# WKV chunks on both diagonals of the array: U, Y and x in the opposite partition half, crossing and staying products alternating, banks laid out anew

## Chip, core and metric

One core of one Trainium2 chip runs the whole program in one launch. The metric is the time of one execution in microseconds (us), the median of several runs. TensorE is called PE here, VectorE DVE, ScalarE ACT, GpSimd POOL, and SyncE SP.

## What is computed

The reference is one inference step of a two-layer decoder for 512 prompt tokens and 8 sample tokens: layer 0 mixes a pooling branch with sparse attention, layer 1 is RWKV-7 time mixing, and each layer ends in an MLP and a per-layer embedding. The change lies in the recurrence of layer 1 over the prompt, 16 heads of 64:

```python
def wkv7_scan(s0, r, w, k, v, kk, a):
    def step(S, inp):
        r_t, w_t, k_t, v_t, kk_t, a_t = inp
        sa = jnp.einsum('nhij,nhj->nhi', S, -kk_t)
        S = S * w_t[:, :, None, :] + sa[..., None] * (kk_t * a_t)[:, :, None, :] + v_t[..., None] * k_t[:, :, None, :]
        return S, jnp.einsum('nhij,nhj->nhi', S, r_t)
```

The kernel does not step through 512 tokens. It takes 8 chunks of 64 tokens and does each with matrix products: the scores G of a chunk (four 64x64 blocks for each head), the inverse of a unit triangular 64x64 matrix by doubling (T and U, block sizes 1, 2, 4, ... 32: six levels), then x, SA, the outputs o and the new state S.

## The kernel before

**Layout.** The function `chunks` (line 1603 on) does this stage. The 16 heads lie as 8 blocks n (KC) of two heads; one head of a block is in partitions 0 to 63, the other in 64 to 127. `half_rows` (L1648) runs over these two halves. A 64x64 product whose operands lie in partitions r and whose result goes to partitions r of a PSUM bank uses one quadrant of the 128x128 array: rows r, columns r. In the kernel before, every product of the stage keeps its half, so the quadrants (0,0) and (64,64) are used and the other two are not. In what follows a product that keeps its half is *staying*, one whose result goes to the other half is *crossing*. Each fp32 product is two PE instruction pairs (a weight load and a matmul each), which the profile counts singly.

**Work of a chunk on PE.** `scores` (L1682, four groups q of 8 products, 128 columns), `turn` (L1692, three transposes j of V and of the two tilde matrices, 16 products each, 64 columns), for each level lv `times_t` (L1705, 16 products of 32 columns; PSUM to Y) and, from level 1 on, `t_times` (L1722, 32 products of 32 columns, at the last level 16), then `x_part` (L1735, L1737: 32), `sa_part` (L1747: 16), `o_part` (L1756 to L1761: 48), `s_part` (L1770, L1772: 32), 64 columns each. A level is a chain over the engines: `times_t`, ACT's `y_copy` (L1836), `t_times`, DVE's `tu` (L1957, at the last level L1960). POOL masks G for each level (XL, L1877) two levels ahead.

**Order.** PE's order is written out by hand (the loop over c and lv, L1789 on): chunk c's levels are interleaved with x, SA, o and s of chunk c-1 (levels 0 to 2) and with the scores and turns of chunk c+1 (levels 3 to 5). So PE has 16 to 48 other products between `times_t` and `t_times` of a level and again between `t_times` and the next level. Each engine runs its own list in order. DVE's list in the loop: `tu` of the level, then at level 1 `tilde_sources(c+1)` (L1907, L1908), at level 2 `tilde_targets(c+1)` (L1915 to L1919), at level 3 `new_state(c-1)` (L1968, L1970) and the masks q = 0 and 1 of chunk c+1 (L1924), at level 4 the masks 2 and 3, and at the end `decays(c+2)` (L1897 to L1899, a scan). ACT's: `y_copy` of each level, `xc`, `sac`, `oc` (L1841, L1845, L1849) at levels 0 to 2, and at the end `copies(c+1)` (L1831, the three turned matrices) and then `exps(c+2)` (L1822, L1823), which wait for the scan.

**Banks.** `G_BANK = (2, 3, 6, 7)` holds scores and turns, banks 0 and 1 hold Y, T and U of the two halves hf of the blocks, 4 holds x and o, 5 holds SA and s.

Of the kernel before, what the change touches and what calls it, by code (L numbers as in the profile page):

```python
# [17 lines left out]
ALU = mybir.AluOpType  # L18
ACT = mybir.ActivationFunctionType
# [113 lines left out]
def build(nc, a, o):  # L133

    with ExitStack() as top:
# [1468 lines left out]
        def chunks(R, K, V, L, A, N_):  # L1604
# [5 lines left out]
            with ExitStack() as ctx:  # L1610
# [29 lines left out]
                         "tu_ready uf_ready y_zero xl_ready x_done x_ready sa_done sa_ready o_done s_done s_ready o_read")  # L1640
                (ls_ready, ep_done, em_done, til_ready, g_done, g_ready, tm_done, tm_ready, y_done, y_ready, tu_done,
                 tu_ready, uf_ready, y_zero, xl_ready, x_done, x_ready, sa_done, sa_ready, o_done, s_done, s_ready, o_read) = \
# [5 lines left out]
                half_rows = [(p, slice(64 * p, 64 * p + 64)) for p in range(2)]  # L1648

# [5 lines left out]
                with nc.Block(no_gpsimd_drain=True) as block:  # L1655
# [10 lines left out]
                    G_BANK = (2, 3, 6, 7)  # L1666

                    @block.tensor
                    def _(pe):
                        pe.wait_ge(stage_in, landed)  # L1670

                        def scores(c, q):

                            pe.wait_ge(til_ready, c + 1)
                            if c and q < 3:
                                pe.wait_ge(tm_ready, 3 * (c - 1) + q + 1)
                            elif c:
                                pe.wait_ge(g_ready, 4 * c)
                            for n in range(4):
                                for p, r in half_rows:  # L1680
                                    nn = q % 2 * 4 + n
                                    mm = pe.matmul(P[r, G_BANK[q], n * 128:n * 128 + 128], BK[r, q // 2, nn, :],  # L1682
                                                   AR[r, c % 2, nn, :, :].rearrange("p a t -> p (a t)"),
                                                   start=True, stop=True)
                            mm.then_inc(g_done, 1)

                        def turn(c, j):
                            pe.wait_ge(g_ready, 4 * c + j + 1)
                            for n in range(KC):
                                for p, r in half_rows:  # L1690
                                    x = V[r, n, c * CH:(c + 1) * CH] if j == 0 else BK[r, j - 1, n, :]
                                    mm = pe.matmul(P[r, G_BANK[j], n * CH:(n + 1) * CH], x, ident2[r, :],  # L1692
                                                   start=True, stop=True)
                            mm.then_inc(tm_done, 1)

                        def times_t(c, lv):

                            pe.wait_ge(xl_ready, c * (LEV + 1) + lv + 1)
                            for hf in range(2):
                                if c or lv:  # L1700
                                    pe.wait_ge(tu_ready, tu_no(c, lv, hf) - 2)
                                for n in range(4):
                                    for p, r in half_rows:
                                        t = blocks(Tm(hf)[r, n, :] if lv else ident2[r, :], lv, 0)
                                        mm = pe.matmul(compact(P[r, hf, n * 32:n * 32 + 32], lv),  # L1705
                                                       XL[r, (c * (LEV + 1) + lv) % 2, 4 * hf + n, :], t,
                                                       start=True, stop=True)
                                mm.then_inc(y_done, 1)

                        def t_times(c, lv):  # L1710

                            for hf in range(2):
                                pe.wait_ge(y_ready, y_no(c, lv, hf))
                                for which in range(2):
                                    if which == 0 and lv == LEV:
                                        continue
                                    for n in range(4):
                                        for p, r in half_rows:
                                            u, y = Um(hf)[r, n, :], Y[r, lv - 1, hf, n, :]
                                            w, x = (u, blocks(y, lv, 0)) if which == 0 else (y, blocks(u, lv, 1))  # L1720
                                            at = 128 + 128 * which + 32 * n
                                            mm = pe.matmul(compact(P[r, hf, at:at + 32], lv), w, x,  # L1722
                                                           start=True, stop=True)
                                mm.then_inc(tu_done, 1)

                        def x_part(c):
# [5 lines left out]
                            for n in range(KC):  # L1732
                                at = slice(n * CH, (n + 1) * CH)
                                for p, r in half_rows:
                                    pe.matmul(P[r, 4, at], AR[r, c % 2, n, 0, :], S[r, n, :], start=True, stop=False)  # L1735
                                for p, r in half_rows:
                                    mm = pe.matmul(P[r, 4, at], G[r, c % 2, 1, n, 0, :], tm[r, c % 2, 0, n, :],  # L1737
                                                   start=False, stop=True)
                            mm.then_inc(x_done, 1)

                        def sa_part(c):
                            pe.wait_ge(tu_ready, tu_no(c, LEV, 1))
                            pe.wait_ge(uf_ready, c + 1)
                            pe.wait_ge(x_ready, c + 1)
                            for n in range(KC):
                                for p, r in half_rows:
                                    mm = pe.matmul(P[r, 5, n * CH:(n + 1) * CH], Uf[r, n, :], X[r, n, :],  # L1747
                                                   start=True, stop=True)
                            mm.then_inc(sa_done, 1)

                        def o_part(c, hf):
                            pe.wait_ge(sa_ready, c + 1)
                            for n in range(4 * hf, 4 * hf + 4):
                                at = slice(n * CH, (n + 1) * CH)
                                for p, r in half_rows:
                                    pe.matmul(P[r, 4, at], S[r, n, :], AR[r, c % 2, n, 1, :], start=True, stop=False)  # L1756
                                for p, r in half_rows:
                                    pe.matmul(P[r, 4, at], SA[r, n, :], G[r, c % 2, 0, n, 1, :],
                                              start=False, stop=False)
                                for p, r in half_rows:  # L1760
                                    mm = pe.matmul(P[r, 4, at], tm[r, c % 2, 0, n, :], G[r, c % 2, 1, n, 1, :],  # L1761
                                                   start=False, stop=True)
                            if hf:
                                mm.then_inc(o_done, 1)

                        def s_part(c):
                            for n in range(KC):
                                at = slice(n * CH, (n + 1) * CH)
                                for p, r in half_rows:
                                    pe.matmul(P[r, 5, at], tm[r, c % 2, 1, n, :], SA[r, n, :], start=True, stop=False)  # L1770
                                for p, r in half_rows:
                                    mm = pe.matmul(P[r, 5, at], tm[r, c % 2, 2, n, :], tm[r, c % 2, 0, n, :],  # L1772
                                                   start=False, stop=True)
                            mm.then_inc(s_done, 1)

                        for q in range(4):
                            scores(0, q)
                        for j in range(3):  # L1780
                            turn(0, j)
                        for c in range(NCH + 1):
                            before, after = c > 0, c + 1 < NCH
                            for lv in range(LEV + 1):
                                if c < NCH:
                                    times_t(c, lv)
                                if before and lv == 0:
                                    x_part(c - 1)
# [550 lines left out]
```

## Time and profile before

| | us |
|---|---|
| median of 3 runs (2502.41 to 2506.9) | 2502.58 |
| the profiled execution, own time | 2507.0 |
| its span | 2504.8 |
| the stage changed: first scores to last product | 1610.9 to 1850.7 |
| one chunk in it (two like instructions of chunks c and c+1) | 28.2 |

Over the span PE is busy 88%, its weight loads 79%, DVE 36%, ACT 24%, POOL 25%. These are means over stages with different limits; the stage's own windows are among the rows below. A matmul's length in the profile is modelled and matmuls overlap, so pace is read from start to start.

### The profile page before, as it was taken

To read this page: it belongs to the slowest core of one execution; us is meant where nothing else is said; L and a number is where in the kernel's file an instruction comes from. 1 tells how busy PE (TensorE), PEld (TensorE's weight loads), DVE (VectorE), ACT (ScalarE), POOL (GpSimd) and SP (SyncE) were. 2 spreads that over 40 slices of the span, in tenths; PEclk is the share of its full clock that TensorE was granted. 3 is DMA by queue.
4 is the path that set the end of the run, shared out by engine and by line. 5 is a ranking of instruction groups with operands and counts; after the bars stand their busy time and mean duration, and the time that the engine had idled before them with its cause. 6 is when DMAs were issued, how large, how long until landed. Compare 5 with 4: busy or idle time off the path is not lost. (4 is left out here: it accounts for less than half of the span.)

```text
span 2504.8 us, 49861 instructions
## 1 busy us (share of the span) xinstructions
PE 2201.3 (88%) x22599; PEld 1969.6 (79%) x22599; DVE 892.9 (36%) x1325; ACT 609.7 (24%) x960; POOL 631.7 (25%) x236
## 2 busy tenths in 40 slices
PE   6985997579997999999969888699975589999998
PEld 6974866465666999999967776499952389999998
DVE  2013000125665440142354221555638954203233
ACT  3220000004343432232322222122210133213321
POOL 2300000000001343434321222233335134343432
PEclk9976899776888999999988887699987789999999
DMA  4107472630001222232220210000021022322220
GB/s 162 51 1 259 128 219 88 208 147 1 1 1 34 85 95 100 85 102 85 85 85 17 68 35 12 10 4 4 4 91 42 0 85 93 102 85 97 90 85 35
DMA packets 88814, 186.53 MB, mean 74 GB/s; under 512 B 7256, under 2 KB 66528, under 8 KB 74524
## 3 DMA queue, kind: packets, MB, share of 16 engines
q1 hardware_dynamic: 82844, 174.96, 20.9%
q10 hardware_dynamic: 5760, 8.39, 1.0%
q8 instruction: 178, 2.92, 0.5%
q14 instruction: 32, 0.26, 0.0%
HBM read 167.08 MB, written 16.25 MB: 73 GB/s over the span
## 5 line engine op out<-in xcount | busy, mean ns | idle before, releaser
L257 POOL TENSOR_TENSOR ws_t<-ring,ws_t 128x2048 fp32r<-128x2048 f32 x82 | 377.3, 4602 | 1255.6 <-ACT ws_t L251 1255.6
L234 PE MATMUL P<-hidh,ws_t 128*128 128x260 f32 x2688 | 440.0, 285 | 24.8 <-DVE hidl L270 24.8
L234 PE MATMUL P<-uh,ws_t 128*128 128x260 f32 x2560 | 416.8, 284 | 6.5 <-DVE ul L326 6.5
L234 PEld LDWEIGHTS P<-hidh,ws_t 128*128 128x128 f32 x2688 | 375.0, 191 | 26.2 <-issue 21.7
L234 PEld LDWEIGHTS P<-uh,ws_t 128*128 128x128 f32 x2560 | 353.8, 189 | 7.8 <-DVE ul L326 7.3
L234 PE MATMUL P<-hidl,ws_t 128*128 128x260 f32 x1344 | 273.3, 285 | 0.0
L234 PE MATMUL P<-ul,ws_t 128*128 128x260 f32 x1280 | 258.0, 283 | 0.0
L251 ACT ACTIVATE ws_t<-ring 128x2048 fp32r<-128x2048 f32 x82 | 156.6, 1910 | 293.9 <-PE P L234 286.4
L234 PEld LDWEIGHTS P<-hidl,ws_t 128*128 128x128 f32 x1344 | 209.9, 191 | 0.0
L234 PEld LDWEIGHTS P<-ul,ws_t 128*128 128x128 f32 x1280 | 197.2, 189 | 0.0
L234 PE MATMUL P<-xmh,ws_mix 128*128 128x260 f32 x768 | 143.8, 307 | 26.5 <-DVE xml L270 26.5
L473 DVE TENSOR_TENSOR h<-h,P 128x520 f32<-128x520 f32 x48 | 33.4, 696 | 341.3 <-PE P L234 341.3
L234 PEld LDWEIGHTS P<-xmh,ws_mix 128*128 128x128 f32 x768 | 118.9, 208 | 33.5 <-issue 18.2
L494 DVE SCALAR_TENSOR_TENSOR act<-P,rstd 128x520 f32<-128x520 f32 x64 | 44.8, 700 | 213.6 <-PE P L234 212.2
L234 PE MATMUL P<-xh_in,ws_in 128*128 128x260 f32 x640 | 105.1, 286 | 8.0 <-DVE xl_in L270 8.0
L1877 POOL TENSOR_TENSOR ring<-G,level 128x512 f32<-128x512 f32 x48 | 69.6, 1450 | 141.6 <-DVE ring L1957 90.5
L270 DVE TENSOR_TENSOR hidl<-sqr,hidh 128x520 fp32r<-128x520 f32 x64 | 101.3, 1582 | 4.1 <-ACT hidh L266 4.1
L257 POOL TENSOR_TENSOR ws_mix<-ring,ws_mix 128x2048 fp32r<-128x2048 f32 x12 | 54.7, 4564 | 188.0 <-ACT ws_mix L251 188.0
L234 PEld LDWEIGHTS P<-xh_in,ws_in 128*128 128x128 f32 x640 | 89.6, 192 | 8.6 <-issue 8.1
L445 ACT ACTIVATE sqr<-act 128x520 f32<-128x520 f32 x64 | 40.8, 638 | 217.8 <-DVE act L494 217.8
L234 PE MATMUL P<-xml,ws_mix 128*128 128x260 f32 x384 | 83.7, 302 | 0.0
L1280 ACT ACTIVATE S_<-S_,st_ 128x128 f32<-128x128 f32 (+3 forms) x96 | 53.1, 553 | 123.4 <-DVE st_ L1344 123.4
(337 smaller groups left out, 3369.1 us busy)
## 6 DMA issues: line engine op xcount, KB each, us to landing
ring<-in_weights SPq DMA_DIRECT2D x104, 1024.0 KB, 4.9
ring<-in_rows SPq DMA_DIRECT2D x32, 384.0 KB, 4.5
raw<-in_rows SPq DMA_DIRECT2D x32, 384.0 KB, 4.9
cw<-in_cmp_w SPq DMA_DIRECT2D x1, 4096.0 KB
vs<-in_cv_slc ACTq DMA_DIRECT2D x32, 128.0 KB, 2.8
vs<-in_cv_slc SPq DMA_DIRECT2D x32, 128.0 KB, 2.8
out_kv<-Z SPq DMA_DIRECT2D x1, 3120.0 KB, 11.1
full<-in_win_k SPq DMA_DIRECT2D x12, 256.0 KB, 5.0
```

What stands on the lines that cost most here:

```text
L234: mm = pe.matmul(P[:, n // 2 % 2 * 4 + 2 * m + hf, 0:HT], w, xs[:, i * nk + k, hf * HT:(hf + 1) * HT], start=first_k and w is wh and xs is xh,
L251: act.activation(ws[:, u % 2, 0, :], ring[:, u % RING, :], ACT.Copy).then_inc(whead_ready, 1)
L257: pool.tensor_tensor(ws[:, u % 2, 1, :], ring[:, u % RING, :], ws[:, u % 2, 0, :].bitcast(F32), ALU.subtract).then_inc(wsplit_ready, 1)
L270: dve.tensor_tensor(dst, src, xh.bitcast(F32), ALU.subtract).then_inc(xsplit_ready, 1)
L445: act.activation(sqr[:, m % 2, :], act_[:, m % 2, :], ACT.Square).then_inc(hid_squared, 1)
L473: dve.tensor_tensor(hv, hv, tile(t + m), ALU.add).then_inc(tile_free, 1)
L494: dve.scalar_tensor_tensor(out=halves(act_[:, m % 2, :]), in0=tile(t + m), scalar=0.0, in1=halves(rstd[:, :]), op0=ALU.max, op1=ALU.mult)\
L1280: mm = act.activation(S[:, u % SB, b, 0:n], S[:, u % SB, b, 0:n], ACT.Exp, bias=st[:, u % SB, b:b + 1], accum_out=st[:, u % SB, 2 + b:3 + b])
L1877: pool.tensor_tensor(XL[:, e % 2, :, :], G[:, c % 2, 0, :, 0, :], level[:, lv, :].unsqueeze(1).to_broadcast([128, KC, CH]), ALU.mult).then ...
```

## The change

All of it is in `chunks`.

- U, Y and x are kept in the other partition half than their head. So `times_t` from level 1 on, the first U, the new T of a level, x and SA become crossing products; the new U of a level (both operands in the other half), scores, turns, o and s stay.
- Level 0: `first_t` and `first_u` (16 products each) take the place of `times_t(c, 0)`; the turns 0 and 1 of the same chunk are issued among them, turn 2 among the products of SA. Before, the three turns stood at level 5 of the chunk before.
- `times_t` of levels 1 and 2 alternates with the first halves of o and s, that of levels 3 and 4 with scores 0 and 2; the rest of o, of s and scores 1 and 3 stand behind the level's products. x is computed with the new U of level 5 instead of at level 0 of the next chunk.
- Banks: hf 0 has 0 (Y and T) and 1 (U), hf 1 has 6 and 7; `G_BANK = (2, 3, 2, 3)`, so scores 2 and 3 wait for the masks 0 and 1.
- POOL fills the identity parts of T and U (four copies for each chunk); DVE's `tu_first` shrinks from six instructions to two.
- ACT: `copies(c)` moves behind `exps(c+1)` to the start of chunk c, turn 2's copy behind `sac(c-1)`; `xc(c)` moves to the end of chunk c.

```diff
-                    G_BANK = (2, 3, 6, 7)
+                    G_BANK = (2, 3, 2, 3)
+                        def wait_for_scores(c, q):
+                            pe.wait_ge(til_ready, c + 1)
+                            if q < 2 and c:
+                                pe.wait_ge(tm_ready, 3 * c)
+                            elif q >= 2:
+                                pe.wait_ge(g_ready, 4 * c + q - 1)
...
+                        def new_t(lv, hf, n, r, rx):
+                            u, y = Um(hf)[rx, n, :], Y[rx, lv - 1, hf, n, :]
+                            return pe.matmul(compact(P[r, 6 * hf, 128 + 32 * n:160 + 32 * n], lv), u, blocks(y, lv, 0),
...
+                        def level_0(c):
+                            wait_for_times(c, 0)
+                            for hf in range(2):
+                                wait_for_tu(c, 0, hf)
+                                pe.wait_ge(g_ready, 4 * c + hf + 3)
+                                for n in range(4):
+                                    for r, rx in row_pairs:
+                                        first_u(c, hf, n, r, rx)
+                                        turned(c, hf, 2 * n, r)
+                                    for r, rx in row_pairs:
+                                        mt = first_t(c, hf, n, r)
+                                        mm = turned(c, hf, 2 * n + 1, r)
...
+                        def sa_and_turn(c):
+                            if c:
+                                wait_for_sa(c - 1)
+                            if c < NCH:
+                                pe.wait_ge(tm_ready, 3 * c + 1)
                             for n in range(KC):
+                                for r, rx in row_pairs:
+                                    if c:
+                                        ms = sa_part(n, r, rx)
+                                    if c < NCH:
+                                        mm = turned(c, 2, n, r)
...
+                            if live:
+                                wait_for_times(c, 1)
+                            if before:
+                                pe.wait_ge(sa_ready, c)
...
+                            for lv in (3, 4):
+                                q = 2 * (lv - 3)
+                                if live:
+                                    wait_for_times(c, lv)
+                                    if after:
+                                        wait_for_scores(c + 1, q)
+                                    for hf in range(2):
+                                        wait_for_tu(c, lv, hf)
+                                        for n in range(4):
+                                            for r, rx in row_pairs:
+                                                mt = times_t(c, lv, hf, n, r, rx)
+                                                if after and n % 2:
+                                                    mm = score(c + 1, q, 2 * hf + n // 2, r)
...
+                                    products(c, lv)
+                                if after:
+                                    scores(c + 1, q + 1)
...
-                        copies(0)
                         for c in range(NCH + 1):
-                            for lv in range(LEV + 1):
+                            if c < NCH:
+                                copies(c, (0, 1))
+                            if c:
+                                sac(c - 1)
+                            if c < NCH:
+                                copies(c, (2,))
+                            for lv in range(1, LEV + 1):
...
+                            if c < NCH:
+                                xc(c)
                             if c + 2 < NCH:
                                 exps(c + 2)
...
+                                if lv == 0:
+                                    if c:
+                                        pool.wait_ge(tu_ready, tu_no(c - 1, LEV, 1))
+                                        pool.wait_ge(uf_ready, c)
+                                    for hf in range(2):
+                                        pool.tensor_copy(Tm(hf)[:, :, 1::2],
+                                                         ident2[:, 1::2].unsqueeze(1).to_broadcast([128, 4, 32]))
+                                        pool.tensor_copy(Um(hf)[:, :, 0::2],
```

## Rows read from the trace of the kernel before

**Rows 1.** Busy time, granted clock by stretch: from:to, length, engines' busy us (count), PEclk.

```profile
1628.70:1638.80 10.10, 9.29 (x136) 9.29 (x138) 2.83 (x5) 0.55 (x2) 1.44 (x2) 0.50 0.01 2
...
1640.00:1800.00 160.00, 159.10 (x5113) 158.43 (x5110) 94.72 (x170) 43.56 (x104) 52.34 (x40) 1.00 0.02 4
```

**Rows 2.** PE in time order, one chunk: start, us, instructions; [idle before <-releaser].

```profile
1678.17 1.07 PE L1705 MATMUL P<-ring 64*64 64x32 f32 x32
1679.13 1.15 PE L1747 MATMUL P<-rstd,ring 64*64 64x64 f32 x32
1680.08 0.64 PE L1722 MATMUL P<-Y,ring 64*64 64x32 f32 x16
...
1690.67 1.09 PE L1682 MATMUL P<-AR,BK 64*64 64x128 f32 x16 [0.15 <-DVEq L1919]
```

**Rows 3.** PE in time order, other stages with small tiles.

```profile
390.23 0.59 PE L847 MATMUL P<-full,Z 128*64 128x512 f32 x1
390.29 0.59 PE L847 MATMUL P<-raw,Z 128*64 128x512 f32 x1
390.66 0.59 PE L847 MATMUL P<-full,Z 128*64 128x512 f32 x1
...
406.43 7.35 PE L866 MATMUL P<-Z,cw 64*64 64x62 f32 x256
...
431.72 0.67 PE L899 MATMUL P<-ident,full 128*32 128x128 f32 x16 [2.02 <-ACT VCt L911]
...
471.77 1.05 PE L1045 MATMUL P<-vs,PT 128*3 128x64 f32 x16
```

**Rows 4.** DVE in time order: a tilde step, then new state and scan.

```profile
1701.87 0.29 DVE L1960 TENSOR_TENSOR ring<-ring,P 128x128 f32<-128x128 f32 x1 [0.18 <-PE P L1722]
...
1715.93 0.42 DVE L1957 TENSOR_TENSOR ring<-ring,P 128x256 f32<-128x256 f32 x1 [0.46 <-PE P L1722]
...
1716.94 1.79 DVE L1918 TENSOR_TENSOR AR<-full,E 128x512 f32<-128x512 f32 x1
...
1721.82 0.42 DVE L1957 TENSOR_TENSOR ring<-ring,P 128x256 f32<-128x256 f32 x1 [0.51 <-PE P L1722]
1722.16 0.68 DVE L1968 TENSOR_TENSOR S<-S,P 128x512 f32<-128x512 f32 x1
1722.87 1.30 DVE L1970 TENSOR_TENSOR S<-S,Eend 128x512 f32<-128x512 f32 x1
1724.10 1.27 DVE L1924 TENSOR_TENSOR G<-P,tri 128x512 f32<-128x512 f32 x2
...
1730.04 0.29 DVE L1960 TENSOR_TENSOR ring<-ring,P 128x128 f32<-128x128 f32 x1 [0.18 <-PE P L1722]
```

**Rows 5.** ACT, DVE and POOL in time order, round the scan and the copies.

```profile
1605.55 1.24 DVE L1899 TENSOR_TENSOR_SCAN E<-restart,E 128x520 f32<-128x520 f32 x1
...
1698.68 0.40 POOL L1884 COPY ring<-ring 128x256 f32<-128x256 f32 x1 [3.23 <-DVE ring L1957]
...
1730.85 2.22 DVE L1899 TENSOR_TENSOR_SCAN E<-restart,E 128x520 f32<-128x520 f32 x1
...
1731.93 0.60 ACT L1831 ACTIVATE ring<-P 128x512 f32<-128x512 f32 x1 [0.34 <-PE P L1692]
1733.10 0.64 ACT L1822 ACTIVATE E<-E 128x520 f32<-128x520 f32 x1 [0.57 <-DVE E L1899]
...
1843.18 0.33 PE L1756 MATMUL P<-AR,S 64*64 64x64 f32 x4 [0.75 <-ACT SA L1845]
```

**Rows 6.** PE in time order: first matmul after an idle stretch, in brackets.

```profile
774.87 1.11 PE L1234 MATMUL P<-ident,S_ 128*128 128x128 f32 x6 [2.06 <-ACT PT_ L1291]
...
1224.81 0.51 PE L234 MATMUL P<-uh,ws_t 128*128 128x260 f32 x2 [2.94 <-DVE ul L326]
```

**Rows 7.** Busy time and granted clock of the stretches right after these.

```profile
775.30:778.70 3.40, 3.40 (x17) 2.74 (x15) 1.42 (x6) 0.98 (x2) 0.00 (x0) 0.50 0.02 5
...
1225.90:1229.20 3.30, 3.11 (x11) 2.81 (x11) 1.97 (x4) 0.00 (x0) 0.00 (x0) 0.50 0.70 283
```

More of the change, by code:

```diff
@@ L1648, in chunks @@
                 half_rows = [(p, slice(64 * p, 64 * p + 64)) for p in range(2)]
+                row_pairs = [(slice(64 * p, 64 * p + 64), slice(64 * (1 - p), 64 * (1 - p) + 64)) for p in range(2)]
                 blocks = lambda x, lv, odd: x.rearrange("p (m two w) -> p m two w", two=2, w=1 << lv)[:, :, odd, :]
@@ L1687, in turn @@
[L1687 to L1694, printed above, removed]
@@ L1696, in times_t @@
-                        def times_t(c, lv):
-                            pe.wait_ge(xl_ready, c * (LEV + 1) + lv + 1)
[L1699 to L1724, printed above, removed]
@@ L1726, in x_part, with score @@
-                        def x_part(c):
+                        at = lambda n: slice(n * CH, (n + 1) * CH)
+                        def wait_for_scores(c, q):
[4 more added lines that the diff above has]
+                                pe.wait_ge(g_ready, 4 * c + q - 1)
+                        def score(c, q, n, r):
+                            nn = q % 2 * 4 + n
+                            return pe.matmul(P[r, G_BANK[q], n * 128:n * 128 + 128], BK[r, q // 2, nn, :],
+                                             AR[r, c % 2, nn, :, :].rearrange("p a t -> p (a t)"), start=True, stop=True)
@@ new lines, in scores, with turned @@
+                        def scores(c, q):
+                            wait_for_scores(c, q)
+                            for n in range(4):
+                                for r, _ in row_pairs:
+                                    mm = score(c, q, n, r)
+                            mm.then_inc(g_done, 1)
+                        def turned(c, j, n, r):
+                            x = V[r, n, c * CH:(c + 1) * CH] if j == 0 else BK[r, j - 1, n, :]
+                            return pe.matmul(P[r, G_BANK[j], at(n)], x, ident2[r, :], start=True, stop=True)
@@ new lines, in wait_for_times, with wait_for_tu, times_t @@
+                        def wait_for_times(c, lv):
+                            pe.wait_ge(xl_ready, c * (LEV + 1) + lv + 1)
+                        def wait_for_tu(c, lv, hf):
+                            if c or lv:
+                                pe.wait_ge(tu_ready, tu_no(c, lv, hf) - 2)
+                        def times_t(c, lv, hf, n, r, rx):
+                            return pe.matmul(compact(P[rx, 6 * hf, n * 32:n * 32 + 32], lv),
+                                             XL[r, (c * (LEV + 1) + lv) % 2, 4 * hf + n, :],
+                                             blocks(Tm(hf)[r, n, :], lv, 0), start=True, stop=True)
@@ new lines, in first_t, with first_u @@
+                        def first_t(c, hf, n, r):
+                            return pe.matmul(P[r, 6 * hf, 128 + n * 32:160 + n * 32],
+                                             XL[r, c * (LEV + 1) % 2, 4 * hf + n, :], ident2[r, 0::2],
+                                             start=True, stop=True)
+                        def first_u(c, hf, n, r, rx):
+                            x = XL[r, c * (LEV + 1) % 2, 4 * hf + n, 1::2]
+                            return pe.matmul(P[rx, 6 * hf + 1, 128 + n * 32:160 + n * 32], ident2[r, :], x,
+                                             start=True, stop=True)
@@ L1731, in x_part, with x_from_s, x_from_v, wait_for_sa @@
                                 pe.wait_ge(o_read, c)
[L1732 to L1741, printed above, removed]
+                        def x_from_s(c, n, r, rx):
+                            pe.matmul(P[rx, 4, at(n)], AR[r, c % 2, n, 0, :], S[r, n, :], start=True, stop=False)
+                        def x_from_v(c, n, r, rx):
+                            return pe.matmul(P[rx, 4, at(n)], G[r, c % 2, 1, n, 0, :], tm[r, c % 2, 0, n, :],
+                                             start=False, stop=True)
+                        def wait_for_sa(c):
                             pe.wait_ge(tu_ready, tu_no(c, LEV, 1))
@@ L1766, in s_part, with sa_part @@
[L1766 to L1774, printed above, removed]
+                        def sa_part(n, r, rx):
+                            return pe.matmul(P[r, 5, at(n)], Uf[rx, n, :], X[rx, n, :], start=True, stop=True)
@@ new lines, in o_from_s, with o_from_sa, o_from_v @@
+                        def o_from_s(c, n, r):
+                            pe.matmul(P[r, 4, at(n)], S[r, n, :], AR[r, c % 2, n, 1, :], start=True, stop=False)
+                        def o_from_sa(c, n, r):
+                            pe.matmul(P[r, 4, at(n)], SA[r, n, :], G[r, c % 2, 0, n, 1, :], start=False, stop=False)
+                        def o_from_v(c, n, r):
+                            return pe.matmul(P[r, 4, at(n)], tm[r, c % 2, 0, n, :], G[r, c % 2, 1, n, 1, :],
+                                             start=False, stop=True)
@@ new lines, in o_part, with s_part @@
+                        def o_part(c, n):
+                            for r, _ in row_pairs:
+                                o_from_s(c, n, r)
+                            for r, _ in row_pairs:
+                                o_from_sa(c, n, r)
+                            for r, _ in row_pairs:
+                                mm = o_from_v(c, n, r)
+                            return mm
+                        def s_part(c, n):
+                            for r, _ in row_pairs:
+                                s_from_sa(c, n, r)
+                            for r, _ in row_pairs:
+                                mm = s_from_v(c, n, r)
+                            return mm
@@ new lines, in _ @@
+                            live, before, after = c < NCH, c > 0, c + 1 < NCH
+                            if live:
+                                level_0(c)
+                            sa_and_turn(c)
+                            if live:
+                                wait_for_times(c, 1)
+                            if before:
+                                pe.wait_ge(sa_ready, c)
+                            for hf in range(2):
+                                if live:
+                                    wait_for_tu(c, 1, hf)
+                                for n in range(4):
+                                    if live:
+                                        for r, rx in row_pairs:
+                                            mt = times_t(c, 1, hf, n, r, rx)
+                                    if before and n % 2:
+                                        o_part(c - 1, 2 * hf + n // 2)
+                                if live:
+                                    mt.then_inc(y_done, 1)
@@ new lines, in _ @@
+                            if live:
+                                products(c, 1)
+                            if before:
+                                for n in range(4, KC):
+                                    mm = o_part(c - 1, n)
+                                mm.then_inc(o_done, 1)
+                            if live:
+                                wait_for_times(c, 2)
+                            for hf in range(2):
+                                if live:
+                                    wait_for_tu(c, 2, hf)
+                                for n in range(4):
+                                    if live:
+                                        for r, rx in row_pairs:
+                                            mt = times_t(c, 2, hf, n, r, rx)
+                                    if before and n % 2:
+                                        s_part(c - 1, 2 * hf + n // 2)
+                                if live:
+                                    mt.then_inc(y_done, 1)
@@ new lines, in _ @@
+                            if live:
+                                wait_for_times(c, LEV)
+                                for hf in range(2):
+                                    wait_for_tu(c, LEV, hf)
+                                    for n in range(4):
+                                        for r, rx in row_pairs:
+                                            mt = times_t(c, LEV, hf, n, r, rx)
+                                    mt.then_inc(y_done, 1)
+                                last_products_and_x(c)
@@ L1823, in exps, with copies @@
                             act.activation(Em, Lc, ACT.Exp, scale=-1.0).then_inc(em_done, 1)
-                        def copies(c):
+                        def copies(c, which):
                             if c >= 2:
@@ L1828, in copies @@
                                 act.wait_ge(s_done, c - 1)
-                            for j in range(3):
+                            for j in which:
                                 act.wait_ge(tm_done, 3 * c + j + 1)
```

143 lines of the change are left out of this document (67 added, 76 removed).

## The prediction

> **What bounds the kernel now.** I read the busy time by stretch first, then PE in order of time, then the other engines. In the stage of the WKV chunks PE is busy 159 of 160 us at full clock, DVE 95, POOL 52, ACT 44 [rows 1]: PE bounds it, and every other engine waits for PE. Two like instructions of DVE in neighbouring chunks stand 28.17 us apart [rows 4]; 8 chunks make nearly the whole stage. PE's pace inside is the same for 32 and for 64 moving columns: 32 pairs in 0.95 us, some 29 ns a pair [rows 2]; 16 score pairs of 128 columns take 1.09 us less the length of one (0.27), 54 ns. Counted over a chunk (64 score pairs, 832 others): (28.17 - 0.26 - 64 x 0.0545) / 832 = 29.3 ns. Two quadrants are in use in turn, so each quadrant takes a pair every 58.6 ns.
>
> **Can the two idle quadrants run beside them?** This decides. One strip of columns alone, 64 moving columns and a tiny weight load, takes 0.9 us for 16, 56 ns each (L1045) [rows 3]. Two column halves with all rows in common run side by side: matmuls of 512 columns start 0.06 us apart (390.23 and 390.29) and each half's next follows 0.43 us later, which is full speed for each. Four column strips of 128 columns give 16 starts in 0.40 us (L899) [rows 3]: 27 ns each, a quarter of the 0.11 us that one takes at 56 ns for 64 columns. Row halves run side by side in the stage itself. So neither sharing rows nor sharing columns costs pace. The only place with all four quadrants is L866: 256 pairs in 7.35 us less 0.28, 27.6 ns a pair, no better than two quadrants. But its moving operand takes every 16th token, a stride of 64 bytes; 62 columns at 110 ns a quadrant are twice the 54 ns that L1045's pace gives. I read it as four quadrants in parallel, each slowed by its stride, and take 14.65 ns a pair where all four alternate (58.6 / 4); the other reading, 27.6, is the far end and the rival below.
>
> The Trainium skill, "SBUF — State Buffer", section "Door 1", says that SBUF has 16-byte lines and that each access which crosses to a new line pays a penalty, fp32 strides beyond four elements thus; by it L866 is slow for its stride and the sum stays as below, without it the pace of L866 would stand for four quadrants and the sum would be the rival's. The trace has no strided read on one quadrant alone that would show it.
>
> **The change part by part: PE's work.** I count products on the busier diagonal, 0.117 us each (two pairs of 58.6), scores 0.218. Level 0 (64 products, 24 on each staying quadrant): 2.81. SA with turn 2: 8, 0.94. Level 1: the first half of o (12) beside `times_t` (8), 1.41; its products, 8 and 8, 0.94; the rest of o, two quadrants only, 1.41. Level 2: 0.94, 0.94, and the rest of s 0.94. Levels 3 and 4, each: 0.94 (8 crossing beside 4 scores of 0.87), 0.94, scores alone 0.87. Level 5: `times_t` alone 0.94, then x with U, 16 crossing, 1.87. Sum 18.6 us instead of 27.9, and 16 products more than before are in it.
>
> **What is late next.** The same list was also cover, and the waits of the other engines come out. (a) SA and turn 2 now wait for ACT's copy of turn 0, and that copy stands behind the exps, which wait for DVE's scan; queued behind it on ACT are the SA copy, the copy of turn 2 and level 1's `y_copy`. From the last U on DVE to the first exp 3.06 us (1730.04 to 1733.10) [rows 4, 5], two exps 1.2, the copy 0.60, and 0.2 for the last product to land: 5.1 after level 5, less 2.81 of level 0: 2.25. The scan took 1.24 us with POOL idle and 2.22 beside POOL's mask product [rows 5]; POOL now has four small copies there first, so the wait lies between 1.25 and 2.25: 1.7. (b) Level 1 waits for SA's copy before `times_t`, with nothing in between: where nothing covers it, the trace shows 0.75 us of idle behind a matmul's end [rows 5], 0.9 from its start. (c) `y_copy` inside levels 2 to 5: 0.7 together. (d) `times_t` of level 3, and with it everything behind it on PE, now waits for the tilde targets, which before only scores waited for (idle 0.15) [rows 2]: DVE needs 2.80 us from U's second half to their end (1715.93 to 1718.73) [rows 4], with 0.2 and 0.06 at the ends and 0.94 of s in between: 2.1. (e) Scores 2 now share bank 2 with scores 0, so level 4 waits for mask 0, and mask 0 stands on DVE behind the new state: 2.28 us (1721.82 to 1724.10), half of 1.27 for the mask, 0.25 at the ends, less 0.87 of scores: 2.3. The waits add up to 7.7, the chunk to 26.3 us.
>
> **Costs taken as nothing.** POOL's four copies of 128x128: the nearest row is 0.40 us for 128x256 [rows 5], so 0.2 to 0.4 each; DVE's `tu_first` needs them and stands behind the scan until 3.3 us into the chunk, when even 1.6 us of copies are done; `tu_first` itself (twice 0.42, the size of L1957 in rows 4, for six smaller instructions before) ends at 4.2, and level 1 begins at 6.4. If that cover went, up to 0.8 us a chunk. `xc` at the end of the chunk is done before the exps can start. No DMA is touched.
>
> **The edges.** The 96 pairs of turns before the first chunk (2.8 us at 29.3) go, level 0 of the first chunk grows by 1.9: -1. At the end x (32 products, 1.9 us) has moved into the last chunk while the waits for SA and S stay: bounds -3 and 0.
>
> **The clock.** Before, the stage runs at 1.00 throughout but for one place: in the first chunk, which has no filler, it stood at 0.50 from 1628.7 to 1638.8 [rows 1]. Elsewhere an idle stretch of 2.06 us and one of 2.94 at full clock were each followed by 3.3 to 3.4 us at 0.50 [rows 6, 7]. The new waits (d) and (e), over 2 us each, stand close together, so I expect at least one fall in each chunk. Half clock doubles the quadrant's 58.6 ns: 3.4 us of it cost up to 1.7, part of which falls into the next wait: 0.9 a chunk, +7; from nothing to +2.6 a chunk, if it lasts 10 us as in the first chunk (5 us of work lost, 2.4 of it inside a wait), +21.
>
> **Sum.** 8 x (26.3 - 28.2) = -15, edges -1, clock +7: -9. The profiled execution took 2507.0 us (span 2504.8 and 2.2 round it), 4.4 above the median of 2502.6; against itself it becomes 2498, and the median 2494.
>
> **Rivals.** First, slower: the pace does not rise when four quadrants alternate (they share something, or PE cannot issue faster), so the change does not do what its name says. For: L866's 27.6 ns, and none of these rows is faster than 27. Against: the two column halves and the four strips above. At 29.3 ns PE's work is 27.9 + 0.9 for 16 more products = 28.8, (d), (e) and (b) stay, (a) shrinks to 0.8 as level 0 takes 3.75: 6.1 of waits, 34.9 us a chunk, +54 - 1: 2555. At 27.6 it is some +44: 2546. It decides at about 19 ns a pair, where work and waits make 28.2. The Trainium skill, "TensorE: Matmul & The Clock Gate", Part 1, states that starts of matmuls never come closer than about 25 ns; by it a chunk would be about 31.7 us and the time an estimated 2529, and no run here shows whether that holds over several quadrants.
>
> Second, no change: the falls of the clock last 10 us: -16 + 21 = +5, 2497 to 2508. For: the first chunk [rows 1]. Against: after the longer idle of 2.94 us it was back in 3.3 us, and a chunk ends with 8 us of unbroken work.
>
> Third, faster than forecast: the scan is as quick as alone (-8), no falls, the edges at their best (-3): -15 - 8 - 3 = -26, 2477 (in its chance, 2472 to 2479). Against: waits of over 2 us and a steady clock do not go together in rows 6 and 7.
>
> **Chances.** Forecast (2479 to 2497) 0.46, third rival 0.06, second 0.18 (0.14 within 0.2%, 0.04 above), first 0.30. About 5 us, 0.2%, is what a measurement of this kernel can tell from no change. Faster 0.52, same 0.14, slower 0.34. The range 2475 to 2537 leaves out about 0.04 below and 0.15 above, the worse part of the first rival.
>
> **What would show it.** In the new trace: two DVE scans 26 to 27 us apart; 32 pairs of a level's products in some 0.5 us instead of 0.95 (right), or still 0.9 (first rival). PE idle of about 2 us before level 3, released by the tilde step (L1919 before), and before level 4, released by a mask; idle before SA, released by ACT's copy; 0.9 before level 1. A granted clock below 1.00 in the stage, with its price in the pairs' pace. The prediction is wrong in its core if PE stays without waits, or if the alternating pairs keep 27 ns or more.

## The result and the profile after

The changed kernel takes 2519.21 us (median of 11, 2511.16 to 2527.78) against 2506.9 (2501.28 to 2509.85) for the kernel before in the same runs: ratio 1.0056, interval 1.004 to 1.0073, slower by some 14 us. The forecast was 2494, 9 us less than a base of 2502.6 from three runs; 4 of the 25 us between forecast and result are the base, which came out higher in these runs. In the profiled executions the stage itself (first scores to last product) went from 239.8 to 260.5 us and lost 20.7 us; 8.3 of these are hidden by earlier stages, which the change does not touch and which happened to run shorter.

The windows view of the stage, in the columns of [rows 1]:

```profile
1640.00:1800.00 160.00, 114.47 (x4659) 107.91 (x4662) 77.01 (x130) 36.17 (x91) 55.60 (x55) 0.91 0.02 4
```

PE was busy 159 of 160 us before; now it stands still for 45 of them, at a mean granted clock of 0.91. DVE's scans, a chunk apart:

```profile
1665.61 1.24 DVE L2026 TENSOR_TENSOR_SCAN E<-restart,E 128x520 f32<-128x520 f32 x1
1696.10 1.24 DVE L2026 TENSOR_TENSOR_SCAN E<-restart,E 128x520 f32<-128x520 f32 x1
1728.09 1.24 DVE L2026 TENSOR_TENSOR_SCAN E<-restart,E 128x520 f32<-128x520 f32 x1
1761.77 1.24 DVE L2026 TENSOR_TENSOR_SCAN E<-restart,E 128x520 f32<-128x520 f32 x1
1793.58 1.24 DVE L2026 TENSOR_TENSOR_SCAN E<-restart,E 128x520 f32<-128x520 f32 x1
```

The scans are 30.5 to 33.7 us apart, 32.0 on average, where before it was 28.17 and 26.3 was forecast. The scan itself is as quick as it is alone. PE in time order, SA (L1752, crossing) and turn 2 (L1698, staying) in turn, answers to [rows 2]:

```profile
1668.77 0.24 PE L1698 MATMUL P<-ident,BK 64*64 64x64 f32 x2
1668.80 0.23 PE L1752 MATMUL P<-rstd,ring 64*64 64x64 f32 x2
1668.83 0.24 PE L1698 MATMUL P<-ident,BK 64*64 64x64 f32 x2
1668.86 0.23 PE L1752 MATMUL P<-rstd,ring 64*64 64x64 f32 x2
...
1669.59 0.24 PE L1698 MATMUL P<-ident,BK 64*64 64x64 f32 x2
```

Four pairs start every 0.06 us: 56 starts from 1668.77 to 1669.59, 14.6 ns each. The prediction had decided for 14.65, and that was right. So the loss lies between such stretches. PE's waits, 1640 to 1800, by what ended them (us in total, times, longest):

```profile
PE P L1708 <- POOL ring L1994: 10.3, 7, 2.0
PE P L1708 <- DVE G L2051: 9.6, 5, 2.4
PE P L1729 <- issue: 4.8, 4, 1.6
PE P L1708 <- issue: 4.7, 7, 0.9
PE P L1755 <- issue: 3.8, 3, 1.4
PE P L1724 <- issue: 2.3, 2, 1.6
PE P L1765 <- issue: 2.2, 2, 1.2
PE P L1698 <- issue: 2.1, 2, 1.2
```

Two waits are the ones forecast: the masks (L2051) before level 4, and, named after POOL, the tilde targets before level 3. That name is a pitfall; POOL, DVE's tilde step and PE round one such wait, cut from three timelines:

```profile
1680.28 1.74 POOL L1994 TENSOR_TENSOR ring<-G,level 128x512 f32<-128x512 f32 x1 [4.22 <-DVE ring L2079]
...
1680.80 1.77 DVE L2045 TENSOR_TENSOR AR<-full,E 128x512 f32<-128x512 f32 x1
...
1682.72 0.25 PE L1708 MATMUL P<-ring 64*64 64x32 f32 x2 [2.04 <-POOL ring L1994]
```

POOL had been done at 1682.02; the tilde step ended at 1682.57 and PE started 0.15 later. The other waits say "issue": no semaphore ends them. Over all lines of the view they are 25.4 us in 160. The kernel before has one such line:

```profile
PE P L1722 <- issue: 0.2, 1, 0.2
```

The forecast wait for the copy of SA, 0.7 a chunk just before level 1, is named "issue" in three chunks (2.1 us) and POOL in the others; a tilde wait of 0.56 is also among the 25.4. The rest stand at no particular product; three of them in a row:

```profile
1671.61 0.21 PE L1761 MATMUL P<-G,ring 64*64 64x64 f32 x1 [0.44 <-issue]
...
1675.35 0.21 PE L1755 MATMUL P<-AR,S 64*64 64x64 f32 x1 [1.40 <-issue]
...
1678.83 0.24 PE L1729 MATMUL P<-ring,Y 64*64 64x32 f32 x1 [0.73 <-issue]
```

But they stand at a fixed distance. If the PE instructions of the trace are numbered in program order (each weight load, its matmul, the semaphore instructions), all 24 stops of over 0.3 us between 1640 and 1800 that are none of the waits for masks, tildes or copies fall on the same number modulo 256. These 24 add up to 22.6 us. In the trains and in every run below in which four quadrants alternate it is the same number. The queue and the rate that belong to them, 1660 to 1700 (each figure 1 us, GB/s):

```profile
GB/s 0 16 0 0 0 16 0 0 0 16 0 0 16 0 0 0 16 0 0 16 0 0 0 0 16 0 0 0 0 16 0 0 0 0 25 0 0 0 25 0
...
q8 instruction: 10, 0.16, 1.7%
```

A 16 is one packet of 16,384 bytes of instructions, 256 of 64 bytes. Over the whole program q8 carried 180 of them (178 before), and PE issues 46,088 instructions (45,558 before): 180.03 and 177.96 blocks of 256. So q8 feeds PE. A block comes every 3.4 to 5.2 us here, though four quadrants use one up in 128 x 14.6 ns = 1.87 us. This gave three theories, tested below. Theory A: a block of 256 PE instructions cannot begin sooner than some 3.4 to 3.8 us after the one before it. Theory B: only waits for engines and the clock count. Theory C: the quadrants share something after all.

### The profile page after: what moved, and what is told of

Same layout as the page of the kernel before. It is cut to its first block and busy times, and to the rows that moved or that the text cites. A ratio compares the mean times of both kernels' runs of the same rounds, so it can differ in the third digit from the quotient of the medians.

```text
span 2517.4 us, 50412 instructions
## 1 busy us (share of the span) xinstructions
PE 2148.0 (85%) x22855; PEld 1915.9 (76%) x22855; DVE 881.6 (35%) x1293; ACT 608.2 (24%) x960; POOL 645.1 (26%) x268
## 5 line engine op out<-in xcount | busy, mean ns | idle before, releaser
L1708 PE MATMUL P<-ring 64*64 64x32 f32 x1280 | 56.6, 239 | 34.3 <-POOL ring L1994 12.4
```

The source lines that it names most:

```text
L1708: return pe.matmul(compact(P[rx, 6 * hf, n * 32:n * 32 + 32], lv), XL[r, (c * (LEV + 1) + lv) % 2, 4 * hf + n, :], blocks(Tm(hf)[r, n, :], ...
```

## The experiments

**Trains of products without waits.** They stand behind PE's last product of the changed kernel, in one run made for its trace. The first train (the other three, and what `one` and `col` are, are left out here):

```diff
+for n in range(64):
+    for r, rx in row_pairs:
+        pe.matmul(P[rx, 0, col(n)], S[r, n % 8, :], AR[r, 0, n % 8, 0, 0:32], **one)
+        pe.matmul(P[r, 1, col(n)], S[r, n % 8, :], AR[r, 0, n % 8, 0, 0:32], **one)
...
```

> The kernel after, with four trains of products added behind PE's last product, no wait in them and 64 rows and 64 weight columns each: 256 products of 32 columns, crossing and staying in turn (four quadrants, 512 pairs, 1024 PE instructions); 256 staying ones of 32 columns; 128 staying ones of 64 columns whose moving operand takes every 16th fp32 element; 128 of 128 columns on four quadrants. Theory A (instruction supply: PE's instructions come in blocks of 256, 16,384 bytes, and a block cannot begin sooner than some 3.4 us after the one before): the first train runs at 14.6 ns a pair in bursts with stops of 1.5 us between them, 3.4 to 3.7 us per 256 instructions and 11 to 14 us in all. Theory B (supply costs nothing, only waits for other engines and the clock slowed the new kernel): 7.5 us without a stop. Theory C (the quadrants share something): 13.8 to 15 us, evenly 27 to 29 ns a pair, no stops. The second train takes 15 us by all three (29.3 ns). The third: 14 us if the stride slows the read as the prediction assumed (55 ns a pair on two quadrants), 7.5 us if it does not. The fourth: 7.0 us (27.3 ns a pair) if quadrants are independent, 14 us by theory C.

First the trains by line (min/median/max ns, first and last start; L1932 is the crossing half of the first train, L1936 the two-quadrant train, L1939 the strided one, L1943 the crossing half of the one with 128 columns), then the first train's first two stops, then windows with the granted clock:

```profile
L1932 PE MATMUL P<-AR,S x256: 219/219/313, 1864.1 to 1878.3; 64*64 64x32 f32 x128
L1936 PE MATMUL P<-AR,S x512: 291/291/291, 1878.4 to 1905.6; 64*64 64x32 f32 x171
L1939 PE MATMUL P<-AR,S x256: 283/283/344, 1905.7 to 1919.8; 64*64 64x64 f32 x128
L1943 PE MATMUL P<-AR,S x128: 269/269/320, 1919.4 to 1926.6; 64*64 64x128 f32 x128
```

```profile
1865.79 0.23 PE L1933 MATMUL P<-AR,S 64*64 64x32 f32 x2
1865.80 0.26 PE L1932 MATMUL P<-AR,S 64*64 64x32 f32 x2
1865.85 0.23 PE L1933 MATMUL P<-AR,S 64*64 64x32 f32 x2
...
1869.15 0.24 PE L1932 MATMUL P<-AR,S 64*64 64x32 f32 x1 [1.74 <-issue]
...
1873.17 0.31 PE L1932 MATMUL P<-AR,S 64*64 64x32 f32 x1 [1.77 <-issue]
```

```profile
1865.75:1869.57 3.82, 2.08 (x141) 1.97 (x137) 0.00 (x0) 0.00 (x0) 0.00 (x0) 1.00 0.21 73
...
1873.89:1877.63 3.74, 3.63 (x140) 3.50 (x137) 0.00 (x0) 0.00 (x0) 0.00 (x0) 0.50 0.01 4
1878.40:1905.70 27.30, 27.30 (x521) 27.30 (x517) 0.00 (x0) 0.00 (x0) 0.00 (x0) 0.50 0.01 2
1908.40:1919.40 11.00, 11.00 (x204) 11.00 (x204) 0.00 (x0) 0.00 (x0) 0.00 (x0) 1.00 0.01 3
```

The first train took 14.2 us, just over theory A's 14: four starts in 0.06 us, then a stop of 1.74 us, and exactly 256 instructions later one of 1.77. Its total alone would also fit theory C; the stops between quick stretches do not. Each of the first two windows holds the starts of some 256 instructions: 3.82 us at full clock, of which PE worked 2.08, and 3.74 at 0.50, of which it worked 3.63. At half clock the array's work fills the same time, so there the fall costs nothing. The second train (two quadrants) was to take 15 us and took 27.2, with the clock at 0.50 throughout: 53 ns a pair and no stop. The strided train: 256 starts in 14.1 us, 55 ns a pair on two quadrants at 1.00 and 57 at 0.50. The 128-column train: 27 to 28 ns a pair on four quadrants (7.2 us), as theory A and B have it if quadrants are independent, and half of theory C's 14 us.

**Every product in its own half.** One line of the kernel after changes:

```diff
-row_pairs = [(slice(64 * p, 64 * p + 64), slice(64 * (1 - p), 64 * (1 - p) + 64)) for p in range(2)]
+row_pairs = [(slice(64 * p, 64 * p + 64), slice(64 * p, 64 * p + 64)) for p in range(2)]
```

> The kernel after with every product in its own half (the opposite half of each row pair set to the same half): same instructions, same order, same waits, two quadrants. The prediction's sum for this is 34.9 us a chunk, +54 against the kernel before, 2555 us. Theory A (instruction supply) and theory B (waits and clock) both say 34 to 36 us a chunk and 2550 to 2565, since at 29.3 ns a pair a block of 256 instructions needs 3.75 us and the supply no longer binds. Theory C (crossing gives no pace): as the kernel after, 31.8 us a chunk, 2519.

2590.8 us, ratio 1.0356 (1.033 to 1.0381). All three theories missed it: it is slower than 2565. Two scans, and the same window as above:

```profile
1690.13 1.24 DVE L2026 TENSOR_TENSOR_SCAN E<-restart,E 128x520 f32<-128x520 f32 x1
1731.29 1.24 DVE L2026 TENSOR_TENSOR_SCAN E<-restart,E 128x520 f32<-128x520 f32 x1
```

```profile
1640.00:1800.00 160.00, 144.71 (x3610) 142.36 (x3608) 58.52 (x101) 28.30 (x70) 43.26 (x43) 0.78 0.01 3
```

A chunk takes 41 to 44 us at a mean clock of 0.78, and PE has no stop at a block. The array bounds here, so half clock is paid in full. Theory C is out: with this order of work crossing is worth 10 us a chunk, the price of the clock included. What I missed is what the clock takes once the array is the bound.

**Masks first.** DVE does masks 0 and 2 before the level's `tu`, the new state behind mask 1.

```diff
+                                if after and lv in (3, 4):
+                                    mask(c + 1, 2 * (lv - 3))
                                 if c < NCH:
                                     tu(c, lv) if lv else tu_first(c)
...
-                                if before and lv == 3:
-                                    new_state(c - 1)
                                 if after and lv in (3, 4):
-                                    mask(c + 1, 2 * (lv - 3))
                                     mask(c + 1, 2 * (lv - 3) + 1)
+                                if before and lv == 3:
+                                    new_state(c - 1)
```

> The kernel after with DVE's masks 0 and 2 put before the level's T and U update, and the new state behind mask 1. The wait for mask 0 before level 4 (2.0 to 2.4 us a chunk) goes. Theory B: a chunk loses about 1.6 us (31.8 to 30.2, less 13 us in all, 2506). Theory A: the same wait goes, but what it covered of the supply comes out: 0.8 to 1.6 us a chunk, 2506 to 2513, and no block of 256 PE instructions in the stage takes under 2.9 us.

2507.41 us, ratio 1.0011 (1.0002 to 1.002): 12 us of the loss are gone, which fits both theories. The shortest time from one place of a stop to the next, 256 instructions on, is 3.4 us in the same window, above the bound of 2.9. Of the waits of over 1 us that a semaphore ends, only the tildes' is left:

```profile
PE P L1708 <- POOL ring L1994: 10.4, 7, 2.1
PE P L1729 <- issue: 4.2, 4, 1.3
```

**Masks first, tildes early.** In addition `tilde_sources(c + 1)` stands at level 0 and `tilde_targets(c + 1)` at level 1:

```diff
-                                if after and lv == 1:
+                                if after and lv == 0:
                                     tilde_sources(c + 1)
-                                if after and lv == 2:
+                                if after and lv == 1:
                                     tilde_targets(c + 1)
```

> As the run with the masks first, and DVE makes the tilde sources of the next chunk behind level 0 and the tilde targets behind level 1, so that level 3 no longer waits for them (2.0 us a chunk). Theory A (supply): 7.5 blocks a chunk at 3.5 us are 26 us, so a chunk goes to 26.5 to 28.5 us, 2490 to 2505; idle of PE that no semaphore ends stays, 1 to 1.6 us before the products that begin a block, and no block is under 2.9 us. Theory B (waits and clock): the waits left are short, the work is 18.6 us, and a chunk goes to 23 to 25 us, 2465 to 2480. If the falls of the clock are the cause, they go with the waits of over 2 us, and the mean granted clock of the stage rises to near 1.00.

2497.24 us, ratio 0.9967 (0.9952 to 0.9982): faster than the kernel before by some 8 us. Two of its scans, its waits (first four lines), window, and instruction rate from 1680 to 1720:

```profile
1639.81 1.24 DVE L2026 TENSOR_TENSOR_SCAN E<-restart,E 128x520 f32<-128x520 f32 x1
1667.50 1.24 DVE L2026 TENSOR_TENSOR_SCAN E<-restart,E 128x520 f32<-128x520 f32 x1
```

```profile
PE P L1729 <- issue: 6.6, 6, 1.9
PE P L1708 <- issue: 5.9, 9, 0.7
PE P L1724 <- issue: 4.7, 6, 1.4
PE P L1708 <- POOL ring L1994: 2.9, 4, 0.7
```

```profile
1640.00:1800.00 160.00, 122.78 (x5393) 114.61 (x5387) 76.08 (x149) 42.33 (x106) 59.73 (x63) 0.98 0.02 5
```

```profile
GB/s 0 0 16 0 0 16 0 0 0 16 0 0 8 16 0 0 0 16 8 0 0 0 0 16 0 0 0 16 0 0 16 0 0 16 0 0 0 16 0 0
```

The waits of 2 us are gone and the clock is at 0.98, yet PE still stands 37 of 160 us, and the idle without a releaser has grown from 25.4 to 33.8 us. The POOL line that is left is the 0.7 us for the copy of SA, misnamed as above. A chunk takes 27.8 us on average over five scan steps, not the 23 to 25 of theory B. From one place of a stop to the next it is now 3.3 to 5.2 us, 3.8 on average, and none is under 2.9; q8's packets start 3.3 to 5.6 us apart.

**Fewer and more instructions.** Level 0 is bound by 48 staying products on two quadrants; its 16 crossing ones (`first_u`) have array time to spare. One kernel drops them and lets DVE write U's columns across the halves, the other issues them twice. The first, cut (DVE's new wait for POOL and the rest of its first update are left out):

```diff
 for r, rx in row_pairs:
-    first_u(c, hf, n, r, rx)
     turned(c, hf, 2 * n, r)
...
+for r, rx in row_pairs:
+    dve.tensor_tensor(U[rx], x[r], eye[r, 1, :].unsqueeze(1).unsqueeze(1).to_broadcast([64, 2, 4, 32]), ALU.add)
```

> As the run with masks and tildes early, but the 16 crossing products of level 0 that carry U's columns to the other half are gone (64 PE instructions a chunk fewer); DVE writes these columns across the halves in two instructions of 64 partitions (some 0.8 us of DVE, which is idle there). The work on the array that bounds level 0 stays: 48 staying products, 24 on each of two quadrants, 2.81 us. Theory A (supply of instructions, some 3.7 us per block of 256 in that run): a quarter of a block, 0.9 us a chunk, 7 us in all, 2490 us. Theory B (array work and waits): the removed products ran on quadrants with time to spare, 0 us, 2497.

> As the run with masks and tildes early, but each of the 16 crossing products of level 0 is issued twice (64 PE instructions a chunk more, the same values written again). They run on the two crossing quadrants, which then have 16 pairs each beside 48 on a staying one, so the array's bound of level 0 stays at 2.81 us. Theory A: a quarter of a block, 0.9 us a chunk more, 7 us in all, 2504 us. Theory B: 0 us, 2497.

(Issued twice they are 16 products, 32 pairs, on each crossing quadrant beside 48 pairs on a staying one; the second text has half of it.) Without them: 2490.14 us, ratio 0.994 (0.9925 to 0.9955), the fastest of all here. Twice: 2505.05, ratio 1.0002 (0.9993 to 1.0011). The page's row of instruction packets of each, in this order:

```profile
q8 instruction: 178, 2.92, 0.5%
```

```profile
q8 instruction: 182, 2.98, 0.5%
```

Four blocks more, 14.9 us more: 3.7 us a block. One rival is that the doubled products cost array time after all. The timelines leave little room for it: level 0, from its first to its last `first_t` and less its stops, takes 2.8 to 3.2 us in the run without them and 3.1 to 3.5 with them twice, 1.6 us in all over the eight chunks. The single profiles of the runs with 180 blocks (the one before) and 178 do not show their step (27.8 us a chunk in both, 29.3 in the run with 182). The profiled execution with 180 happened to be a quick one, 2492.77 us, and the one with 178 had three falls of the clock between 1640 and 1800; so the step from 180 to 178 rests on the medians.

**No waits, every product in its own half.** The masks-and-tildes kernel with the `row_pairs` of the second experiment.

> As the run with masks and tildes early, with every product in its own half. The array needs 29.3 ns a pair on two quadrants, 28.8 us a chunk by the prediction's count; the waits for tildes and masks are gone, so 29.5 to 31.5 us a chunk and 2512 to 2530 us by theory A. That would leave 2 to 4 us a chunk (not the 10 of the prediction's sum) as what the crossing is worth. If the supply costs nothing (theory B), the crossing kernel would be at 22 us and the difference 7 us a chunk or more.

2518.65 us, ratio 1.0048 (1.0034 to 1.0063), chunks of 30.03 us:

```profile
1640.00:1800.00 160.00, 156.34 (x4891) 155.19 (x4889) 69.80 (x137) 37.14 (x94) 54.69 (x58) 0.99 0.02 4
```

```profile
PE P L1708 <- issue: 3.5, 5, 0.7
```

PE is busy 156 us; the idle without a releaser is 3.5 us, all of it 0.7 before level 1, and there is no stop at a block. Same instructions, same blocks: the supply shows only when the array is faster than it. Crossing is worth 2.2 us a chunk between scans (21.4 us of the time, 2.7 a chunk), as theory A has it, not the 7 or more of theory B.

## Why the prediction was wrong

**The pace: right.** It is 14.6 ns a pair on four quadrants, in the kernel and in the train. The reading of L866 [rows 3] also held: a strided read of 64 columns takes 110 ns on a quadrant, twice a dense one.

The Trainium skill, "TensorE: Matmul & The Clock Gate", Part 1, gives 25 ns as the floor between starts of matmuls; the trace differs, with 14.6 ns between starts on different quadrants, so that floor does not hold across quadrants here; the 2529 us worked out from it came within 10 us of the result by luck.

**What failed: PE's work taken as 18.6 us a chunk.** The step multiplied products by the array's time and took it that instructions are there when the array wants them; their supply was put at nothing. Where it binds they come at 3.8 us per 256 on average, 30 ns a pair, and no two packets of q8 start less than 3.2 us apart between 1640 and 1800 in any of these runs. Before, 256 instructions took 3.6 to 4.9 us on the array, 4.0 on average, so the limit lay just below and left only 0.2 us of idle. The first rival named the possibility ("or PE cannot issue faster") and its price of 27.6 ns, but I gave it to the array's sharing and argued it away with rows of 16 or fewer matmuls, well inside one block. A limit per 256 instructions cannot show there. The one long row, L866, ran at the pace of its stride (110 / 4 = 27.5 ns), which is so near that of the supply that it could not tell the two apart. The stops at every 256th instruction cost 4.5 us a chunk here (22.6 x 32.0 / 160).

The Trainium skill, "Runtime: NRT & Kernel Launch", section "Instruction fetch mechanics", names blocks of 16 KiB, 256 instructions, fetched while the current one runs, at a cost "mostly hidden". The size of the blocks agrees with q8's packets; hidden the fetch was in the kernel before, and not here, by 22.6 us of idle in 160.

**The waits.** (d) tildes: forecast 2.1, measured 2.0 in four chunks of five and 0.6 in the fifth. (e) masks: 2.3, measured 1.5 to 2.4, 1.9 on average. (b) SA's copy: 0.9, measured 0.7. Taking masks and then tildes out of the way gave back 12 and 10 us, of some 13 and 12 that seven such waits are. (a) was put at 1.7 and is nearly nothing, 0.8 in one chunk of five: the scan takes 1.24, and level 0, slowed by the supply, ends (1668.7) when ACT's copy does (1668.5). (c), 0.7, shows as no wait of its own.

**The clock.** Falls came in every chunk, as forecast, but they last 3.4 to 10.2 us, 27 us of the 160, 5.5 a chunk rather than 3.4. Their price was not measured by itself. Of a chunk's 32.0 us PE stands for 9.1: 4.5 for instructions, 1.7 for tildes, 1.9 for masks, 0.7 for SA's copy, 0.2 for turn 0's. It is busy for 22.9, against the 18.6 of the forecast. The 4.3 more hold the price of half clock, at most half of 5.5 by estimate where 0.9 was forecast, and the ends of the last matmuls before each of some eight stops, 0.2 us each; the two are not separated. That the price is small where four quadrants alternate and large where two do is shown, by the first two experiments.

**The edges.** Of the 20.7 us, the five steps from scan to scan up to the last one shown lost 17.8, what comes after the last scan 6.0, and the first chunk gave back 3.1 (31.3 us from scan to scan instead of 34.4). The effect of the edges, forecast at -1, is not separated from the rest.

**The first rival's time** (2546 to 2555) was too high, I take it, because a slow supply and the waits cover each other in part, where its sum added them up; no run shows this by itself.

## What to carry to other kernels

When many small products are packed to run side by side, count PE's instructions as well as its array time: below some 30 ns a pair the instructions themselves arrived too late here, and fewer of them helped (7 us for 64 fewer a chunk). Idle of an engine that no semaphore ends, at a fixed distance in instructions, is the sign, and the packets of the instruction queue confirm it. Before an order of work is thinned out, look for what each engine could do a level earlier: moving DVE's masks and tildes gave 22 us here, as much as the doubled pace of the array once they are moved (21 us).

## What the hardware showed that I had not expected

- The instruction queue of PE gives 256 instructions every 3.8 us on average where it binds, and never in less than 3.2 between 1640 and 1800. The transfer itself is short (ten packets, 1.7% of 16 engines in 40 us, 1.1 us each), so most of that time is not the transfer. What it is stays open.
- A read at a stride of 64 bytes paces a quadrant at 110 to 114 ns for 64 columns at either clock, a dense one at 58.6 ns at full clock.
- In the trains the clock fell to 0.50 at 1870.9, after the stop of 1.74 us, and stayed there for 37 us, though PE had no stop in the last 35 of them; in the stage before, unbroken use of two quadrants kept 1.00 [rows 1]. The runs do not settle why.
